# Moving the scaling and summing of four modulation chunks from ScalarE and VectorE to GpSimd

## What was changed

`pool_sum` on GpSimd now does chunks 11, 13, 15 and 17 whole: one multiplication of the chunk by `cond`, then a tree of three additions; after it, GpSimd issues the next odd chunk's transfer. The scalings on ScalarE and the `scaled_sum` on VectorE are gone. VectorE sums chunk 10 whole before the heads, and chunks 12, 14, 16 and 18 two tiles per head in heads 0 to 3, 4 to 7, 8 to 11 and 12 to 15, where it did four tiles in each of two heads before. The counts that the transfers wait for are changed to fit, and VectorE adds GpSimd's four chunks to `s_ada` at head 12.

```diff
--- before.py
+++ after.py
@@ -81,8 +81,7 @@
 UNIT_BANK = {0: 4, 1: 5, 4: 6, 5: 7, 2: 4, 3: 4, 6: 5, 7: 4}
 UNIT_AT = {u: n for n, u in enumerate(UNIT_BANK)}
 OUT_BANK = (4, 5, 4, 4)
-
-SCALED_ADA = {2: 11, 6: 13, 10: 15, 14: 17}
+POOL_ADA = (11, 13, 15, 17)
 
 
 COL_ADA, COL_NORM, COL_COND, COL_AQ, COL_AK, COL_VG = 0, 64, 96, 104, 105, 106
@@ -243,7 +242,7 @@
         s_first_used = sem("first_ada_used")
         s_first = [sem(f"first_ada_loaded{a}") for a in range(FIRST_ADA)]
         s_bias = sem("bias_rows_loaded")
-        s_scaled = sem("ada_chunk_scaled")
+        s_pool_ada = sem("pool_ada_chunk_done")
         s_norm = sem("head_normalised")
         s_relb = sem("relb_loaded")
         s_row = sem("row_loaded")
@@ -446,15 +445,40 @@
                     pool.wait_ge(s_qss, 2 * q + t + 1)
                     rinv(rinv8[:, t], mean8[:, t], ss8[:, t], DH, s_qr)
 
+            def pool_sum(a):
+
+                n = POOL_ADA.index(a)
+                pool.wait_ge(s_araw[1], 16 * (a // 2 - 3))
+                v = ada_raw[:, 1]
+                own.inc(nc.gpsimd.tensor_tensor(v, v, cond[:].unsqueeze(2)
+                                                .to_broadcast([P, KT, AW]), ALU.mult))
+                for m in (4, 2):
+                    own.wait()
+                    own.inc(nc.gpsimd.tensor_tensor(v[:, 0:m], v[:, 0:m], v[:, m:2 * m], ALU.add))
+                own.wait()
+                nc.gpsimd.tensor_tensor(ada_acc[:, (a + ADA_AT) % ADA_KEPT, :], v[:, 0], v[:, 1],
+                                        ALU.add).then_inc(s_pool_ada, 1)
+                pool.wait_ge(s_pool_ada, n + 1)
+                pool.dma_start(ada_raw[:, 1].rearrange("p a b -> p (a b)"), adastream[a + 2])\
+                    .then_inc(s_araw[1], 16)
+
             ada_load(adastream[8], 0, 4)
             ada_load(adastream[9], 1, 8)
             head_rinv(0)
-            ada(10, 1)
+            ada_load(adastream[10], 0, 9)
             head_rinv(1)
-            ada(11, 3)
+            ada_load(adastream[11], 1, 10)
+            ada_load(adastream[12], 0, 11)
+            pool_sum(11)
+            ada_load(adastream[14], 0, 12)
             head_rinv(2)
+            pool_sum(13)
             head_rinv(3)
-            ada(14, 8)
+            ada_load(adastream[16], 0, 13)
+            pool_sum(15)
+            pool_sum(17)
+            ada_load(adastream[18], 0, 14)
+            ada(20, 2)
             norm(1)
             with pool.Fori(0, 7) as i:
                 ada_turn(i, 22, 2)
@@ -650,15 +674,6 @@
                     last.then_inc(s_exp, 1)
                 if h < 6:
                     hi_part(9 + h // 2, h % 2, CW)
-                if h in (2, 3, 6, 7, 10, 11, 14, 15):
-                    a, q = SCALED_ADA[h - h % 2], h % 2
-                    if q == 0:
-                        act.wait_ge(s_araw[1], 16 * (a // 2 - 3))
-                    for k in range(4 * q, 4 * q + 4):
-                        last = act.activation(ada_raw[:, 1, k], ada_raw[:, 1, k], ACT.Copy,
-                                              scale=cond[:, k:k + 1])
-                    if q == 1:
-                        last.then_inc(s_scaled, 1)
                 if h == 3:
                     hankel(act, 8, row[:, 0:D]).then_inc(s_late[0], 16)
                     head_square(3, 0)
@@ -1138,18 +1153,9 @@
             dve.wait_ge(s_bias, 32)
             mask(row[:, 0:D])
             mask(gate[:])
+            ada_part(10, 10)
             unit_lo(4)
             unit_lo(5)
-
-            def scaled_sum(a):
-
-                dve.wait_ge(s_scaled, (a - 9) // 2)
-                v = ada_raw[:, 1]
-                for m in (4, 2):
-                    own.inc(nc.vector.tensor_tensor(v[:, 0:m], v[:, 0:m], v[:, m:2 * m], ALU.add))
-                    own.wait()
-                nc.vector.tensor_tensor(ada_acc[:, (a + ADA_AT) % ADA_KEPT, :], v[:, 0], v[:, 1],
-                                        ALU.add).then_inc(s_ada, 1)
 
             dve.wait_ge(s_dist, 16)
             marks = ()
@@ -1170,6 +1176,15 @@
                     last.then_inc(s_max, 1)
                 if h >= 3:
                     normalise(h - 3)
+                if h < HEADS:
+
+                    a, q = 12 + 2 * (h // 4), h % 4
+                    if h == 12:
+                        dve.wait_ge(s_pool_ada, len(POOL_ADA))
+                        dve.sem_inc(s_ada, len(POOL_ADA))
+                    if q == 0:
+                        marks = ()
+                    marks = ada_part(a, (11, 12, 13, 18)[h // 4], range(2 * q, 2 * q + 2), marks)
                 if 1 <= h <= 5:
                     lo_part(9 + (h - 1) // 2, (h - 1) % 2, CW)
                 if h == 4:
@@ -1196,11 +1211,6 @@
                     unit_lo(7)
                 if h in (9, 10):
                     lo_part(15, h - 9, CW)
-                if h in (4, 8, 12, 16):
-                    scaled_sum(9 + h // 2)
-                if h in (0, 1, 4, 5, 8, 9, 12, 13, 16, 17):
-                    a, q = 10 + h // 4 * 2, h % 2
-                    marks = ada_part(a, a, range(4 * q, 4 * q + 4), marks if q else ())
                 if h == 11:
                     dve.wait_ge(s_late[1], 16)
                     mask(gate[:])
```

## What the kernel has to compute

```python
cond = jax.nn.silu(c)
for i in range(DEPTH):
    mod = cond @ ada_w[i] + ada_b[i]                 # 1024 -> 6 * 1024
    sh1, sc1, g1, sh2, sc2, g2 = [t[:, None, :] for t in jnp.split(mod, 6, axis=-1)]
    h = rms_norm(x, norm_mix[i]) * (1.0 + sc1) + sh1
    y = chunked_relpos_attention(h, ...)             # i == 0; spatial gating for i == 1
    x = x + g1 * y
    h = rms_norm(x, norm_ffn[i]) * (1.0 + sc2) + sh2
    x = x + g2 * squared_relu_mlp(h, ffn_w1[i], ffn_w2[i])
# attention: 16 heads of 64
q, k, v = jnp.split(h @ w_in, 3, axis=-1)            # q and k are normalised per head
s = jnp.einsum('bihd,bjhd->bhij', qc, kb) + bias
p = jax.nn.softmax(s, axis=-1)
o = jnp.einsum('bhij,bjhd->bihd', p, vb)
```

## Where the time went without the edit

| | us |
|---|---|
| median of 3 runs (lowest to highest) | 1165.96 (1164.94 to 1169.36) |
| profiled execution, its own time | 1164.94 |
| profiled execution, span | 1163.2 |
| TensorE matmuls busy in the span | 1116.8 (96%) |
| VectorE (DVE) busy | 767.2 (66%) |
| ScalarE (ACT) busy | 540.8 (46%) |
| GpSimd (POOL) busy | 94.5 (8%) |

### Its profile

One profiled execution on the slowest core, in us unless ns is written; L12 is line 12 of the kernel. 1 busy time (PEld: TensorE's weight loads), 2 busy tenths in 40 slices (PEclk: granted clock), 3 DMA queues, 4 the chain that ended last, 5 costly groups with the idle time before them and its releaser, 6 DMA issues.

```text
span 1163.2 us, 18462 instructions
## 1 busy us (share of the span) xinstructions
PE 1116.8 (96%) x6206; PEld 947.4 (81%) x6206; DVE 767.2 (66%) x1318; ACT 540.8 (46%) x897; POOL 94.5 (8%) x138
## 2 busy tenths in 40 slices
PE   6998998999999999999999999999999999899997
PEld 6876786999999788899996998999788677788675
DVE  5787767878877667787777465455774562763662
ACT  1555663444444367444343355353555442554531
POOL 1111101000000100100100000000110020110020
PEclk8799898899999799999997999999999999799999
DMA  9865646587786468766764446644566100666001
GB/s 371 308 239 199 203 160 232 182 290 268 280 304 211 147 232 271 248 227 222 246 229 141 145 165 214 198 145 140 177 218 189 43 6 19 200 208 196 19 0 45
DMA packets 58071, 219.12 MB, mean 188 GB/s; under 512 B 6532, under 2 KB 12420, under 8 KB 51880
## 3 DMA queue, kind: packets, MB, share of 16 engines
q1 hardware_dynamic: 49232, 170.02, 42.8%
q0 software_dynamic: 5760, 41.95, 10.1%
q10 hardware_dynamic: 3032, 6.57, 1.8%
HBM read 217.46 MB, written 1.06 MB: 188 GB/s over the span
## 4 chain that ended last, share of the span: by engine, by line
PE 76%; issue 9%; DVE 7%; ACT 3%; POOL 2%; DMA 2%; DVEq 0%; SPq 0%; POOLq 0%; ACTq 0%
PE ps L1483 21%; PE ps L1484 21%; PE ps L1485 21%; DVE w_lo L901 2%; PE ps L1578 2%; POOL rinv L430 2%; PE ps L1930 2%; PE ps L1928 1%; PE ps L1968 1%; PE ps L1550 1%; PE ps L1532 1%; DMA raw<-in_wstream 1%; PE ps L1947 1%; PE ps L1568 1%; PE ps L1845 1%
## 5 line engine op out<-in xcount | busy, mean ns | idle before, releaser
L901 DVE TENSOR_TENSOR w_lo<-raw,w_hi 128x1024 fp32r<-128x1024 f32 (+1 forms) x318 | 357.8, 1168 | 115.0 <-ACT w_hi L528 109.3
L528 ACT ACTIVATE w_hi<-raw 128x1024 fp32r<-128x1024 f32 (+1 forms) x318 | 308.3, 1009 | 162.1 <-DMA raw<-in_wstream 98.1
L1483 PE MATMUL ps<-h_hi,w_hi 128*128 128x256 f32 x704 | 203.0, 288 | 0.7 <-DVE h_lo L982 0.5
L1484 PE MATMUL ps<-h_lo,w_hi 128*128 128x256 f32 x704 | 201.4, 286 | 0.0
L1485 PE MATMUL ps<-h_hi,w_lo 128*128 128x256 f32 x704 | 201.3, 286 | 0.0
L1483 PE MATMUL ps<-w_hi,h_hi 128*128 128x512 f32 (+1 forms) x480 | 190.3, 396 | 3.2 <-DVE h_lo L982 3.2
L1484 PE MATMUL ps<-w_lo,h_hi 128*128 128x512 f32 (+1 forms) x480 | 187.1, 390 | 0.0
L1485 PE MATMUL ps<-w_hi,h_lo 128*128 128x512 f32 (+1 forms) x480 | 186.8, 389 | 0.0
L1483 PEld LDWEIGHTS ps<-h_hi,w_hi 128*128 128x128 f32 x704 | 137.4, 195 | 3.7 <-issue 2.2
L1483 PE MATMUL ps<-w_hi,a_hi 128*128 128x512 f32 x352 | 137.4, 390 | 0.7 <-DVE a_lo L1308 0.7
L1484 PEld LDWEIGHTS ps<-h_lo,w_hi 128*128 128x128 f32 x704 | 137.4, 195 | 0.7
(11 more groups left out here) (176 smaller groups left out, 1361.6 us busy)
## 6 DMA issues: line engine op xcount, KB each, us to landing
raw<-in_wstream SPq DMA_DIRECT2D x296, 512.0 KB, 5.5
ada_raw<-in_adastream POOLq DMA_DIRECT2D x40, 1024.0 KB, 5.2
ada_raw<-in_adastream SPq DMA_DIRECT2D x4, 1024.0 KB, 9.2
arena<-in_adastream SPq DMA_DIRECT2D x4, 1024.0 KB, 10.8
raw<-in_wsmall SPq DMA_DIRECT2D x22, 128.0 KB, 2.2
row<-in_gate_rows ACTq DMA_DIRECT2D x5, 512.0 KB, 4.0
row<-in_params ACTq DMA_DIRECT2D x2, 769.0 KB, 4.1
x<-in_x SPq DMA_DIRECT2D x1, 1024.0 KB, 9.3
```

What stands on the lines that cost most here:

```text
L528: act.activation(w_hi[:, c % SPLIT, at], raw[:, n, 0:width // 2], ACT.Copy)\
L901: nc.vector.tensor_tensor(w_lo[:, c % SPLIT, at], raw[:, (2 * c + h) % RAW, 0:width // 2], w_hi[:, c % SPLIT, at].bitcast(F32), ALU.subtract)\
L1483: nc.tensor.matmul(dst, sh, mh, start=start, stop=False)
L1484: nc.tensor.matmul(dst, sh, ml, start=False, stop=False)
```

## Forecast, written ahead of the run

About 9 us of TensorE's idle time in three 20 us stretches of the first block's heads was taken to bound the gain; +3.4 - 3 - 1.5 - 3, about -4 us, gave 1162 us, range 1156.5 to 1168.5.

## Measured

New time over old: 1.0057, so slower.

| | before | after |
|---|---|---|
| median, us (lowest to highest) | 1168.61 (1163.98 to 1170.67) | 1173.15 (1168.15 to 1181.77) |
| ratio, 95% interval | 1 | 1.0057 [1.0041, 1.0075] |
| span of the profiled execution, us | 1163.2 | 1172.3 |

A forecast was written before the change was run, and what follows sets the result against it.

The forecast's parts named there:

- GpSimd's time per chunk: GpSimd's multiplication of 2048 elements and sums of 1024, 512 and 256: estimated 8 to 9 us, four chunks about 35 us.
- There is room between the transfers: In the first block's attention heads, GpSimd can fit about 35 us of sums for four chunks between the transfers.
- Chunk 10: Moved whole ahead of the last two key halves: +3.4 us; about 3 us come back near 106 us, at the third projection's inverse norms.
- The scalings taken from ScalarE before the fourth projection: Scalings before the fourth projection's norms: TensorE's gaps allow 1.5 us of gain from removing them.
- The stop for chunk 18: VectorE's stop for chunk 18's transfer at head 12 replaces about 4 us of sums there: about neutral.
- The stretch of 140 to 160 us: TensorE always busy there at a granted clock of 0.78, so this stretch gives nothing.
- The end of the heads: Where 5.7 us of chunks 17 and 18 stood between the last heads, about 3 us are gained.
- The way to a slower end: GpSimd's sums take 14 us beside busy VectorE; chunk 18's transfer some 10 us late, heads after the twelfth stand: 1174 us; slower overall 0.18.

## Review

### Why the prediction was wrong

The forecast was 1162 us, some 4 us under the 1165.96 us then known of the kernel before. The kernel became about 6.6 us slower (ratio 1.0057 [1.0041, 1.0075]).

**The main cause** is that GpSimd's sums hold up VectorE while they work on SBUF. In the changed kernel a low part of 128x1024 took 1757 ns in the mean, up to 4.53 us; with GpSimd kept about as long at work on operands of 8 columns, and the sums left out, it took 1217 ns, as before. Adding wide reads of GpSimd to the kernel before, and nothing else, made it slower by 0.24% [0.06, 0.43]; in its trace 6.3 us were missing at the end of the heads, 2.1 of them lost before the first read. And in the changed kernel with chunk 18 moved back to heads 16 and 17, where VectorE does not wait for its transfer, taking the wide reads away brought the time from 1.0041 to 0.9965 of before, about 8.9 us.

**A second cost stands behind the first:** the wait for chunk 18. VectorE takes it at head 12. But its transfer needs the slot of chunk 16, whose sum VectorE, with two tiles per head, ends only at head 11, and GpSimd issues it after its own sum of chunk 17 and behind the transfer of chunk 19. In the changed kernel the sum of chunk 16 came last, and GpSimd waited 1.10 us for it. Without the wide reads that sum was over 7 us before the issue, and GpSimd's order was the limit. The wait took 6.3 us of VectorE's time in the changed kernel and 11.63 us once VectorE was no longer held up.

So taking away one of the two shows little: without the wide reads 1.0044, with chunk 18 back at heads 16 and 17 1.0041, neither clear of 1.0057 in their intervals, [1.0019, 1.0069] and [1.0016, 1.0067]. Without both, and without the values of the four chunks, the kernel is faster than before, 0.9965 [0.9944, 0.9985]. The difference to 1.0057, about 0.9% or 10.7 us, is what the two cost together. The times do not rank them: where the other is gone, each is worth about 0.8%. The wide reads are called the main cause because they cost time in the kernel before too, where there is no such wait. A part of the difference is TensorE's clock: without both the granted clock was 1.00 from 126 to 182 us. In the changed kernel TensorE, behind held-up low parts, was busy for only 0.66 us of the 4 from 142 to 146, and its clock was 0.50 or 0.51 from 146 to 158 us.

**A third cost is chunk 10 ahead of the key halves.** Moved alone in the kernel before, it left 5.5 us at the end of the heads in the trace; by the times it was 1.0026 [0.9999, 1.0053], so its size in the total is not settled. It is still there in the kernel without the two other costs, 4.5 us at the first maximum.

Step by step:

- GpSimd's time per chunk, said to be 8 to 9 us: right in size. The four sums took 37.1 us, 9.3 each, part of it GpSimd's own waiting for VectorE (a last addition took 0.73 us alone and 1.59 us beside a low part).
- "There is room between the transfers", so that GpSimd's work is free: this is the step that failed. GpSimd's time was costed, but not what it does to VectorE. One multiplication of 3.60 us made a low part of 1.22 us last 4.01 us. The Trainium skill, "Perfetto Trace Analysis", section "Optimizing Scalar/DVE Operations", warns that moving work between GpSimd and VectorE might not help, as they share a read port; the 4.01 us agree.
- Chunk 10, said to cost 3.4 us and to give back 3 near the inverse norms: both missed in size. It cost 4.6 us at the first maximum, and at the second the kernel was 6.7 us late: TensorE, after its wait of 5.0 us for the key halves, went on at a granted clock of 0.53 to 0.62 (86 to 94 us), where 1.00 stood in the kernel before. How much of these 2.1 us chunk 10 caused is open, as two kernels with chunk 10 in its old place also fell to 0.57 and 0.62 (86 to 90 us) and lost 1.5 and 1.6 us. From the maximum of head 4 to that of head 5 only 1.3 us came back.
- The scalings taken from ScalarE before the fourth projection, said to gain 1.5 us: covered by a loss of 5.0 us between heads 7 and 8, where a low part of 4.53 us stood before the key parts that TensorE waits for. Without wide reads that stretch gains 0.8 us.
- The stop for chunk 18, called neutral since it replaces about 4 us of sums: it lasted 6.3 us and put the maximum of head 13 back by 3.2.
- The stretch of 140 to 160 us, where TensorE was always busy, said to give nothing: it had the clock to give. Without the wide reads and the wait for chunk 18 TensorE did 123 matmuls in it at a granted clock of 1.00, where the kernel before did 102 at 0.78.
- The end of the heads, said to gain 3 us: right and a little more, 4.8 us from head 13 to the first addition of the gate.
- The way to a slower end, said to be GpSimd slowed beside VectorE so that chunk 18 comes late: half of it occurred. Chunk 18 came late, but GpSimd took 9.3 us a chunk and not 14; the engine that was slowed most was VectorE. That the 1174 us named for this way lies near the measured 1173.15 is in part luck.

What stays open: wide reads were always taken away or added together with GpSimd's wide writes, so the runs do not part the two. That VectorE's instructions with an operand in PSUM kept their times (0.74 us beside an addition, and they write SBUF too) speaks for the reads. How the 6.6 us divide among the three costs stays open too: where the time goes was read from one trace of each kernel, and of each run that took one cost away alone the interval reaches the changed kernel's.

### What to carry to other kernels

Work moved to an idle GpSimd is not free while VectorE works on operands that all lie in SBUF: cost it as time taken from VectorE as well, and look in the timeline for the two engines' instructions that lie side by side. When sums are spread over more heads, compare the moment of each first use with the moment its transfer can be issued: when its slot comes free, and when the engine that issues it gets there. And where two waits lie one behind the other, undo them together before judging either: here one alone gave 0.13 or 0.16%, within the noise, and both gave 0.9%.

### What the runs showed of the hardware

- VectorE and GpSimd hold each other up on SBUF operands in both directions: a low part went from 1.22 to 4.01 and 4.53 us, a product of 256 columns from 0.48 to 2.59 us, and GpSimd's last addition of 256 columns from 0.73 to 1.59 us. A scaling with a single tensor operand in SBUF (128x256) was held up as well, from 0.35 to 1.65 us beside GpSimd's additions.
- A power of 8 columns on GpSimd takes 1.69 us and leaves VectorE's times alone (1217 ns a low part).
- After TensorE's wait of 5.0 us for the key halves its granted clock was 0.53 from 86 to 90 us, near the 1.2 GHz level, when work resumed. The length of the wait did not decide this by itself: after 1.6 us, in the kernel before with wide reads added, it was 0.57, and after 2.6 us, in the kernel before, it stayed at 1.00.
